# Sample columns joined to the first token block in every projection, window q and k stored in halves, and a new timetable for the window attention

### Which function is being tuned?

```
z = rms_norm(x, norm_g) @ w_in
sb_q, sb_k, sb_v, sb_gate, win_q, win_k, win_v, win_gate = split(z)
win_q, win_k = rms_norm(win_q, q_norm_g), rms_norm(win_k, k_norm_g)   # per head of 64
sb_o  = stick_breaking(sb_q, sb_k, sb_v)      # 8 heads, frame t reads all s < t
win_o = sink_attention(win_q, win_k, win_v)   # 8 query heads, 2 kv heads, own chunk of 64 and 128 frames before
y = x + concat(sb_o * silu(sb_gate), win_o * silu(win_gate)) @ w_out
```

### Which lines change?

Columns: `PIECES` takes the place of `GROUPS`. The first token block and the sample columns, 544 columns that lie side by side, become two pieces of 272; three of 512 follow. The 32-column group is gone. In memory the sample columns stand behind the first 512 token columns.

Window stage: loops are written out. ACT's square waits for the sums of the piece two before, no longer for its normalisation; only the raw copy waits for that. The normalised block is split at once, high half by ACT (`high`), low half by DVE (`low`), and both are stored (`norm_hi`, `norm_lo`); k and the sample's q are stored unsplit too. Weights are loaded a chunk ahead. The rows of V use two buffers.

Pair stage: a chunk is 32 ticks. A 272 piece does two slices per tick, so 4 ticks. A step begins every 11.5 ticks from tick 8 on, its lags are longer, and probabilities have two buffers. A block's halves come by six loads straight into place; the splits on ACT, DVE and POOL are gone. PE no longer waits for the start of the stage, only with the first scores. Sample columns are transposed behind the first block.

Sample stage: the scores against the cache go before the window keys' transposes, and DVE's scans before the window branch. Stick-breaking stage: the loads of x for the second block begin in slot 12, two slots apart, instead of slot 2, three apart.

```diff
+PIECES = [(0, 272), (272, 272), (SB + NS, SB), (2 * SB + NS, SB), (3 * SB + NS, SB)]
+NG = len(PIECES)
...
-GROUPS = [(SB * t, SB) for t in range(NSB)] + [(T, NS)]
-NG = len(GROUPS)
...
@@ window_project_stage, ScalarE
+            def empty(m):
+                n = PIECES[m % NG][1]
+                act.wait_ge(group_ready, m + 1)
+                after(act, summed, m - 1)
+                act.activation(sq[:, m % 2, 0:n], bank[m % 3][:, 0:n], ACT.Square).then_inc(squared, 1)
+                after(act, normed, m - 1)
+                act.activation(raw[:, m % 2, 0:n], bank[m % 3][:, 0:n], ACT.Copy).then_inc(group_free, 1)
...
-                    act.wait_ge(normed, m - 1 + AHEAD)
-                    act.wait_ge(rooted, m - 1 + AHEAD)
...
+            def high(m):
+                n = PIECES[m % NG][1]
+                act.wait_ge(normed, m + 1)
+                act.activation(nh[:, m % 2, 0:n], nst[:, m % 2, 0:n], ACT.Copy).then_inc(n_hi, 1)
...
@@ VectorE
+            def low(m):
+                n = PIECES[m % NG][1]
+                dve.wait_ge(n_hi, m + 1)
+                dve.tensor_tensor(nl[:, m % 2, 0:n], nst[:, m % 2, 0:n], f32(nh[:, m % 2, 0:n]),
+                                  ALU.subtract).then_inc(n_lo, 1)
...
@@ TensorE
+            for m in range(NORMED):
+                take(m)
+                if m:
+                    sum_squares(m - 1)
+            take(NORMED)
...
@@ pair_project_stage
-        CHUNKS, GRID = 3 * PAIRS, DT
+        CHUNKS, TICKS = 3 * PAIRS, 4 * DT
+        PIECE_END = [4, 8, 16, 24, 32]
...
-        PERIOD, OFFSET = 14, 16
-        END = GROUPS_ALL * GRID + GRID
+        BEGIN = [8 + 23 * st // 2 for st in range(STEPS)]
+        END = CHUNKS * TICKS + 12
...
-        prob = sb("b_prob", [P, GROUP, 2 * P])
+        prob = sb("b_prob", [P, 2, GROUP, 2 * P])
...
-        SOFTEN, EXP, SPLIT, NORM, Q_LO, TURN0, TURN1, MIX1 = 0, 4, 5, 6, 8, 10, 13, 16
-        TURN_LAG, STORE_LAG = 3, 6
+        SOFTEN, EXP, NORM, TURN0, TURN1, MIX1 = 0, 5, 8, 14, 18, 22
+        TURN_LAG, SAMPLE_LAG, STORE_LAG = 4, 8, 2
...
@@ SyncE
-                after(sp, q_ready, b)
-                after(sp, k_ready, b)
+                after(sp, scored, 2 * b)
+                cols = slice(merged(P * b), merged(P * b) + P)
+                for half, src in enumerate((s.norm_hi_q, s.norm_lo_q)):
+                    r = slice(half * HD, (half + 1) * HD)
+                    sp.dma_start(f32(qpart[r]), src[:, :, cols]).then_inc(block_in, 16)
                 for half in range(2):
                     r = slice(half * HD, (half + 1) * HD)
-                    sp.dma_start(qraw[r], s.normT_q[:, :, P * b:P * (b + 1)]).then_inc(block_in, 16)
-                    sp.dma_start(kraw[r], s.normT_k[:, :, P * b:P * (b + 1)]).then_inc(block_in, 16)
+                    sp.dma_start(f32(khi[r, :, b % 2, :]), s.norm_hi_k[:, :, cols]).then_inc(block_in, 16)
+                    sp.dma_start(f32(klo[r, :, b % 2, :]), s.norm_lo_k[:, :, cols]).then_inc(block_in, 16)
...
-                st = step_at(x, SPLIT)
-                if st is not None and st % 2 == 0 and st // 2 + 1 < STEPS // 2:
-                    load_block(st // 2 + 1)
+                st = step_at(x, SOFTEN + 1)
+                if st is not None and st % 2 and st + 1 < STEPS:
+                    load_block((st + 1) // 2)
...
@@ ScalarE
-            def split_block(b):
-                act.wait_ge(block_in, 64 * (b + 1))
-                after(act, scored, 2 * b)
-                act.activation(qpart[:], qraw[:], ACT.Copy).then_inc(q_hi, 1)
-                act.activation(khi[:, :, b % 2, :], kraw[:], ACT.Copy).then_inc(k_hi, 1)
...
@@ VectorE
-            def q_lo_block(b):
-                dve.wait_ge(q_hi, b + 1)
-                dve.tensor_tensor(qpart[HD:P], qraw[HD:P], f32(qpart[HD:P]), ALU.subtract).then_inc(q_ready, 1)
...
-                after(dve, probs_turned, 2 * st)
+                after(dve, probs_turned, 2 * st - 2)
...
@@ TensorE
-                pe.wait_ge(q_ready, b + 1)
-                pe.wait_ge(k_ready, b + 1)
+                pe.wait_ge(block_in, 6 * 16 * (b + 1))
+                if st == 0:
+                    pe.wait_ge(start_done, 1)
...
-                if x < GROUPS_ALL * GRID:
-                    atom(x // GRID, x % GRID)
...
+                c, r = divmod(x, TICKS)
+                if c < CHUNKS:
+                    n = NG * c + [r < e for e in PIECE_END].index(True)
+                    if n % NG < 2:
+                        atoms(n, [2 * (r % 4), 2 * (r % 4) + 1])
+                    else:
+                        atoms(n, [r % DT])
...
@@ sample stage, TensorE
-            pe.wait_ge(w_in, 6 * 16)
-            pe.transpose(win[:, 0:P], wk_rows[:], s.ident[:])
...
             pe.wait_ge(kT_ready, 4)
             pe.wait_ge(q_in, 5 * 16)
...
+            pe.wait_ge(w_in, 6 * 16)
+            pe.transpose(win[:, 0:P], wk_rows[:], s.ident[:])
@@ stick-breaking stage, x_pieces
-                    begin = 2 if b == 1 else [p for p in gates if p.b == b - 1][-1].end() + 1
-                    out += [(b, dt) for dt in range(DT) if c == begin + 3 * dt]
+                    begin = 12 if b == 1 else [p for p in gates if p.b == b - 1][-1].end() + 1
+                    out += [(b, dt) for dt in range(DT) if c == begin + (2 if b == 1 else 3) * dt]
```

More of the change, by code:

```diff
@@ L333, in _ @@
+            sp.wait_ge(v_stored, v_stores(NG))
             sp.wait_ge(x_stored, 2 * (NSB - 1) * 16)
[L334 to L335 removed]
+            for g in range(2):
+                sp.wait_ge(stored[g], stored_before(NORMED + (NORMED + g) % 2))
         @block.gpsimd
         def _(pool):
[L339 to L342, removed]
@@ L377, in _ @@
-            split_weights_hi(act, w, 0, 0, group_ready, 0)
[L378 to L397, removed]
@@ L399, in _ @@
+            high(NORMED - 2)
+            empty_v(NORMED + 1)
+            high(NORMED - 1)
+            empty_v(NORMED + 2)
+            rows(0)
+            rows(1)
+            empty_v(NORMED + 3)
+            rows(2)
+            empty_v(NORMED + 4)
+            rows(3)
+            rows(4)
         @block.vector
         def _(dve):
[L401 to L419, removed]
+            def low(m):
+                n = PIECES[m % NG][1]
+                dve.wait_ge(n_hi, m + 1)
+                dve.tensor_tensor(nl[:, m % 2, 0:n], nst[:, m % 2, 0:n], f32(nh[:, m % 2, 0:n]),
+                                  ALU.subtract).then_inc(n_lo, 1)
+            for m in range(NORMED):
+                n = PIECES[m % NG][1]
+                gain = s.qk_gain[:, 0:1] if m // NG < QC else s.qk_gain[:, 1:2]
+                dve.wait_ge(rooted, m + 1)
+                after(dve, normed, m)
+                dve.reciprocal(inv[:, 0:n], root[:, 0:n]).then_inc(inverted, 1)
+                dve.wait_ge(inverted, m + 1)
+                after(dve, stored[m % 2], stored_before(m))
+                dve.wait_ge(group_free, m + 1)
+                dve.scalar_tensor_tensor(out=nst[:, m % 2, 0:n], in0=raw[:, m % 2, 0:n], scalar=gain,
+                                         in1=inv[:, 0:n], op0=ALU.mult, op1=ALU.mult).then_inc(normed, 1)
+                if m:
+                    low(m - 1)
@@ L421, in _ @@
+            low(NORMED - 1)
         @block.tensor
         def _(pe):
-            def sum_squares(m, n, g):
-                pe.wait_ge(squared, m + 1)
[L426 to L435, removed]
-                    if t or not begins:
-                        sum_squares(first + t - 1, GROUPS[t - 1][1], (NG * u + t - 1) % 2)
@@ L439, in _ @@
-            chunk(0, 0, begins=True)
-            with pe.Fori(0, QC // 2) as i:
-                chunk(2 * i + 1, 1)
-                chunk(2 * i + 2, 0)
-            first = NG * (QC + 1)
-            pe.wait_ge(w.lo_ready, QC + 2)
-            def turn_v(t, n):
-                pe.wait_ge(v_raw, t + 1)
-                pe.wait_ge(rooted, first + AHEAD)
-                pe.wait_ge(v_rows, t)
-                pe.wait_ge(v_hi, t)
-                for j in range(max(1, n // P)):
-                    rows = min(n, P)
-                    last = pe.transpose(sums[0][0:rows, j * P:(j + 1) * P], raw[:, 0, j * P:j * P + rows], s.ident[:])
-                last.then_inc(v_turned, 1)
@@ new lines, in sum_squares, with turn_v @@
+            def sum_squares(m):
+                n = PIECES[m % NG][1]
+                pe.wait_ge(squared, m + 1)
+                after(pe, rooted, m - 1)
+                pe.matmul(sums[m % 2][:, 0:n], s.ones_head[:], sq[:, m % 2, 0:n], start=True, stop=True).then_inc(summed, 1)
+            def turn_v(k):
+                b = v_block(k)
+                pe.wait_ge(group_free, v_piece(k) + 1)
+                pe.wait_ge(rooted, NORMED)
+                after(pe, v_rows, k - 1)
+                after(pe, v_hi, (0, 0, 1, 1, 2)[k])
+                if b is None:
+                    last = pe.transpose(sums[k % 2][0:NS, 0:P], vraw[:, 0, SB:], s.ident[:])
+                else:
```

(23 more changed lines are left out.)

486 lines of the change are left out of this document (254 added, 232 removed).

### What does the profiler show before the change?

How to read it: one execution, slowest core, us unless ns; L and a number is a source line. 1 busy time by engine, 2 the same in 40 slices (tenths; PEclk the granted TensorE clock), 3 DMA queues, 4 the chain that set the end, 5 groups by cost and what they waited for, 6 DMA issues and landing times. The chain is left out here.

```text
span 1630.6 us, 23640 instructions
## 1 busy us (share of the span) xinstructions
PE 1458.9 (89%) x7794; PEld 1217.1 (75%) x7794; DVE 1034.8 (63%) x1446; ACT 905.9 (56%) x1922; POOL 598.1 (37%) x497
## 2 busy tenths in 40 slices
PE   3698997999998898896799899989999998999989
PEld 2576785777777777775799789967888777877767
DVE  5355541656655655753467776678878799888841
ACT  7322222454543544452477666667777787777731
POOL 1010012120110120110455864557565677565742
PEclk9798897999898999997799999999999999999999
DMA  5034424443343342334587867666475555434533
GB/s 209 27 142 150 153 66 153 129 127 111 107 126 114 108 142 85 118 124 137 141 267 223 232 196 225 185 189 193 151 216 173 171 177 177 120 117 143 180 120 104
DMA packets 257981, 245.79 MB, mean 151 GB/s; under 512 B 21472, under 2 KB 190296, under 8 KB 257096
## 3 DMA queue, kind: packets, MB, share of 16 engines
q1 hardware_dynamic: 257864, 244.32, 49.4%
HBM read 163.74 MB, written 80.71 MB: 150 GB/s over the span
## 5 line engine op out<-in xcount | busy, mean ns | idle before, releaser
L1318 POOL TENSOR_TENSOR c_weight<-cache_k_rows,f_kept 128x512 f32<-128x512 f32 (+2 forms) x320 | 306.4, 984 | 91.7 <-PE c_turn L1501 79.3
L1424 DVE TENSOR_TENSOR_SCAN f_kept<-f_keep,f_kept,c_score 128x513 f32<-128x513 f32 x192 | 245.2, 1277 | 44.3 <-ACT cache_k_rows L1346 37.2
L1432 DVE TENSOR_TENSOR c_w_lo<-c_turn,c_w_hi 128x512 fp32r<-128x512 f32 (+1 forms) x320 | 191.9, 600 | 79.7 <-ACT c_w_hi L1354 76.8
L1354 ACT ACTIVATE c_w_hi<-c_turn 128x512 fp32r<-128x512 f32 (+1 forms) x320 | 171.4, 536 | 127.8 <-PE c_turn L1501 124.4
L1096 POOL TENSOR_TENSOR f_w_lo<-f_w_raw,f_w_hi 128x1024 fp32r<-128x1024 f32 x64 | 154.0, 2407 | 200.6 <-ACT f_w_hi L1092 200.5
L871 PE MATMUL b_ps<-XH,w_w_hi 128*128 128x512 f32 (+1 forms) x480 | 191.0, 398 | 6.6 <-DVE b_vwin L822 6.6
L1346 ACT ACTIVATE cache_k_rows<-c_score 128x512 f32<-128x512 f32 (+2 forms) x320 | 173.1, 541 | 31.7 <-POOL c_weight L1318 31.5
L873 PE MATMUL b_ps<-XH,w_w_lo 128*128 128x512 f32 (+1 forms) x480 | 184.0, 384 | 0.0
L872 PE MATMUL b_ps<-XL,w_w_hi 128*128 128x512 f32 (+1 forms) x480 | 183.9, 383 | 0.0
L1501 PE MATMUL c_turn<-ident,c_weight 128*128 128x128 f32 x1088 | 172.4, 274 | 4.9 <-POOL c_weight L1318 3.0
L1343 ACT ACTIVATE f_keep<-c_score 128x512 f32<-128x512 f32 (+2 forms) x320 | 171.1, 535 | 10.0 <-PE c_score L1492 5.2
(11 more groups left out here) (227 smaller groups left out, 3251.6 us busy)
## 6 DMA issues: line engine op xcount, KB each, us to landing
f_k<-k_parts SPq DMA_DIRECT2D x80, 256.0 KB, 4.1
f_v<-v_parts SPq DMA_DIRECT2D x80, 256.0 KB, 2.7
f_q<-q_parts SPq DMA_DIRECT2D x64, 256.0 KB, 5.1
f_w_raw<-in_w_in SPq DMA_DIRECT2D x32, 512.0 KB, 4.1
f_w_raw<-in_w_out SPq DMA_DIRECT2D x32, 512.0 KB, 4.4
w_w_raw<-in_w_in SPq DMA_DIRECT2D x18, 512.0 KB, 5.3
x_rows<-in_x_prompt SPq DMA_DIRECT2D x4, 2048.0 KB, 10.1
b_qraw<-normT SPq DMA_DIRECT2D x32, 256.0 KB, 3.9
```

The lines of the kernel that those rows point to most:

```text
L1318: pool.tensor_tensor(weight[:, u.number % 2, j, 0:n], take[:, j, 0:n], kept[:, j, 1:n + 1], ALU.mult).then_inc(weighted, 1)
L1354: act.activation(w_hi[n][:, cols], turn_ps[c % 2][:, cols], ACT.Copy).then_inc(hi_ready, 1)
L1424: dve.tensor_tensor_scan(kept[:, j, down], keep[:, c % 2, down], score[c % 2][:, 0:1].to_broadcast([P, n]), above, ALU.mult, ALU.bypass).t ...
L1432: dve.tensor_tensor(w_lo[n][:, cols], turn_ps[c % 2][:, cols], f32(w_hi[n][:, cols]), ALU.subtract).then_inc(lo_ready, 1)
```

### How long did it take before?

| | |
|---|---|
| time, median of three | 1629.51 us |
| the profiled execution, its own time | 1632.45 us |
| its span in the profile | 1630.6 us |
| mean granted clock of TensorE | 0.945 |
| PE matmul | 1458.9 us busy, 89% |
| PEld weight load | 1217.1 us, 75% |
| DVE | 1034.8 us, 63% |
| ACT | 905.9 us, 56% |
| POOL | 598.1 us, 37% |

### What happened to the run time?

Change in run time: -6.2%.

The changed kernel takes 1529.88 us (median of four, 1528.81 to 1534.72) against 1630.72 us for the kernel before; the ratio is 0.9385, 95% interval 0.9359 to 0.9411. The forecast was 1526. The profiled execution took 1534.72 us, 97.7 us less than that of before.

What follows compares the result with a forecast made beforehand. TensorE (PE) was taken to bound both projection stages, with idle holes that also lower its clock. Savings of 30 (window), 72.5 (pair) and 1 (sample) sum to 103.5 us, giving 1526 us on the median; range 1500 to 1555, chance 0.62.

Steps and rivals of the forecast that it cites:

- Merged columns: Window and pair projections: 272 + 272 columns replace 512 + 32, saving 2.18 us a chunk, 13.1 and 26.1 us.
- The rival worked out from the short gap: Projections: narrow matmuls cost about 25 ns, so merging saves 4.0 us instead of 39.2; about 1561 us, chance 0.02.
- Window stage: Window projections: PE alone rules, 170.0 us against 199.9; 30 us saved, 13 by merging and 17 by stalls.
- the V chunk and its end: End of window projections: 25.4 us of matmuls, last sum and transposes, then an unchanged 12.2 us to the next stage.
- Pair stage, the waits and the clock: Pair projections: all 28.6 us of transposes' waits for normalisation go, and 21.8 us of lost clock with them.
- my example: Pair projections: one transpose wait of 3.10 us, blamed on ACT's splits running 1.37 us ahead of a copy.
- What it adds: Pair projections: a later last step costs 4 us behind the last matmul; six block loads and later stores cost nothing.
- Six loads: Pair projections: a block's loads need 7.5 us of 11.3 available before the next scores, leaving 3.8.
- Sample stage: Scores against the cache go first; a saving of 1 us, bounds +6.8 and −2.6.
- that the waits stay and move to another line: Pair projections, first rival: DVE and ACT throughput binds, so 28.6 and 21.8 drop out; about 1576 us, chance 0.22.
- The prediction's least sum: Whole kernel: the smallest savings, 13.1 + 22.1 − 2.6 = 32.6 us, give about 1594 us, still faster.

Runs made afterwards that it cites:

- e1: Changed kernel with pieces of 512, 32, 512, 512, 512 columns instead of 272, 272, 512, 512, 512 in window and pair projections; 1564.95 us.
- e5: Changed kernel with the weights of the pair stage's first chunk loaded two pieces earlier, in the window stage; 1529.4 us.
- e9: Changed kernel with the old grid (pieces 512, 32, 512, 512, 512 of 8 ticks each, a step each 14 ticks) and old lags; 1614.96 us.
- e10: Changed kernel with the old grid (pieces 512, 32, 512, 512, 512 of 8 ticks each, a step each 14 ticks), long lags kept; 1622.13 us.
- e2: Changed kernel with the old, shorter lags of a window step (4, 6, 10, 13, 16 ticks), block splits still gone; 1555.12 us.
- e3: Changed kernel with unused work like the removed block splits put back on ScalarE and VectorE, long lags kept; 1567.75 us.
- e8: Changed kernel with the weight loads within the pair stage issued 8 ticks earlier; 1528.96 us.
- e11: Changed kernel with both weight loads earlier: the pair stage's first chunk by two pieces, those within the stage by 8 ticks; 1521.96 us.

### Why was the prediction right, and where it was not?

- **Merged columns**: right in the mechanism. 13.1 forecast and 12.5 measured in the window stage; 26.1 and 21.3 in the pair stage, where fewer waits go with the narrow columns. The 272-column matmuls run at a median pitch of 0.126 us in the window stage and 0.125 in the pair stage (at a granted clock of 1.00), as forecast. The rival worked out from the short gap in the Trainium skill ("TensorE: Matmul & The Clock Gate", section "Back-to-back issue gap") was an estimate of about 1534 us for e1; it measured 1564.95.
- **Window stage**: the five normalised chunks came out as built from PE (26 us a chunk against 25.9). The step that failed is the V chunk and its end, forecast at 25.4 + 12.2 us: I had counted its work and not what ScalarE, in program order, waits for there. From the end of the five chunks (near 196.9) to 243.1 it is 46.2 us. The early load gives 4.4 of the 8.6 back (e5); the rest is open.
- **Pair stage, the waits and the clock**: the sum came out and the cause was not the one I gave, so that they agree is in part luck. PE's idle time in the stage fell by 25.0 us (47.4 to 22.5), where 28.6 − 4 = 24.6 were forecast; its busy time fell by 54.1, and less the 26.1 of the columns that is about 28 for the clock, where 21.8 were forecast. I gave 2.8 us per wait to longer lags and half of 1.37 to the splits. Four ticks are 2.8 us only on wide groups; on the 32 columns they are 12 × 0.112 = 1.3. The division moved back too, from 6 ticks to 8, so the transposes gained two ticks on it and not four. And my example is one of the ten waits without a narrow matmul in the 10 us ahead, while the other eight make two thirds of the time. e9 has no splits, e10 has no splits and the long lags, and both waste what the kernel before wasted. What carried it is the grid, in which no tick is as short as the 3 × 0.112 = 0.34 us of the old narrow group (6 × 0.126 = 0.76 and 3 × 0.231 = 0.69 in the changed kernel, 0.67 at the least in e1); only on it are the lags worth 16.9 us (e2) and the missing splits up to 33.8 (e3). Along the path from before to after the stage's 79.1 us are 3.3 (all of the change but grid, lags and columns: e9), −0.2 (lags: e10), 54.7 (grid: e1) and 21.3 (columns); the first two are hardly larger than like stages differ, and another order would share them out differently.
- **What it adds**: the late end is there, but smaller. PE's last product starts at 645.85 and the stage ends at 650.7; PE is idle for the last 4.5 us, and it was for 2.1 before, so 2.3 were added and not 4. Six loads fit, as worked out; the next scores stand 11 ticks behind them at every block, not 10 to 11, which leaves 4.3 us and not 3.8. Not foreseen was the late weight load. It made little more waiting in sum (products and turned rows together 15.1 us before, 17.6 after); earlier weight loads take 5.4 us of the products' 11.1 away (e8). I had looked behind the six issues on the queue for stores and not for the load that ScalarE needs at once.
- **Sample stage**: forecast +1, measured −2.9. The new order does bring the output products closer to the start (27.9 us instead of 29.8), but they ran at half the clock; I had priced the order and not the clock. The stick-breaking stage is 1.3 us longer, less than it differs between runs in which nothing of it was changed (833.5 to 838.3).
- **Rivals**: that the waits stay and move to another line is what e10 does on the old grid; the changed kernel is not there. The prediction's least sum is off: 1629.5 − 32.6 is 1597 and not 1594, which changes no chance.

### What carries over to other kernels?

When actions are placed by a tick count, write down what each tick lasts (here a sixteenth of the columns took half the time), and take out the short ticks before lengthening lags, since every lag that crosses them is shorter than it reads. When an engine's queue gets longer at one point, look for what the next engine needs first behind it, loads above all, not only at the stores.

### What was not expected of the hardware?

The same stage of the same instructions came out at 40 or at 45 to 47 us, by whether TensorE's granted clock rose to 1.00 in the last products. TensorE was busy 8.00 of 8.00 us in both cases: in e11 from 670.3 us on, at 0.50 throughout, and in e5 from 678.2 us on, where the clock rose to 1.00 (0.88 on average). Eight products of 128x128 took 1.16 us in the one and 2.08 in the other.
